# Expert quads in a loop of two instead of four, and the last down columns of a decoder layer in two transfers

## The diff under test

The loop body now has two quads. Quad 0 stands ahead of the loop, quads 1 to 6 are three turns of it, and quad 7 stands behind it; the trip count is set accordingly and read on TensorE within the first quad. The 14 narrow dummies in the loop are gone. The four narrow ones in the last quad become one dummy of 512 columns, and two more of that width stand after the last quad's transposes. The last 512 down columns come as two transfers of 256 columns; each has a semaphore, a PSUM bank, a copy on VectorE and a way back to the tokens of its own. Their products with the first half of the hidden values are made ahead of the wait for the chunk of the first 512 columns, as those of the other half were before.

```diff
-    WARM_LOOP, WARM_LAST = 14, 4
+    WARM_UP, WARM_DOWN = 1, 2
...
-    BODY_QUADS = 4
-    BODIES, BODY_CHUNKS = QUADS // BODY_QUADS, BODY_QUADS * MOE_CHUNKS
+    PAIR_CHUNKS = 2 * MOE_CHUNKS
...
-    LAST_QUAD = BODY_QUADS - 1
+    LAST_QUAD = 1
...
+        y1_last = sb("y1_last", [P, 512], F32, slot_at[3])
...
+        LAST_Y1 = (SC[1][:, 0:CW], PT[0][:, 0:CW])
...
+                elif c == GU_CHUNKS + 2:
+                    sp.dma_start(slots[s][:].rearrange("p (e d) -> p e d", e=QE), wd_v[1, :, e0:e0 + QE, 0:512])\
+                        .then_inc(last_in[c], 16)
                 else:
-                    half = c - GU_CHUNKS - 2
-                    sp.dma_start(slots[s][:].rearrange("p (e d) -> p e d", e=QE),
-                                 wd_v[1, :, e0:e0 + QE, half * 512:(half + 1) * 512]).then_inc(last_in[c], 16)
+                    for i in range(2):
+                        cols = slice(512 + i * CW, 512 + (i + 1) * CW)
+                        sp.dma_start(slots[s][:, i * QE * CW:(i + 1) * QE * CW].rearrange("p (e d) -> p e d", e=QE),
+                                     wd_v[1, :, e0:e0 + QE, cols]).then_inc(last_cols_in[i], 16)
...
-            LAST = LAST_QUAD * MOE_CHUNKS
-            for i in range(SLOTS, LAST):
+            for i in range(SLOTS, SLOTS + MOE_CHUNKS):
                 sp.wait_ge(chunk_used, user_before(i))
-                load_whole(i, 0)
+                load_whole(i, 2)
 
             sp.wait_ge(trips_set, 1)
-            turns = sp.value_load(trips[0:1, 0:1], min_val=BODIES - 1, max_val=BODIES * ROUNDS - 1)
-            with sp.Fori(0, turns) as turn:
-                for i in range(LAST, LAST + BODY_CHUNKS):
-                    sp.wait_ge(chunk_used, turn * BODY_CHUNKS + user_before(i))
-                    load_whole(i % BODY_CHUNKS, (turn + i // BODY_CHUNKS) % BODIES)
+            more = sp.value_load(trips[0:1, 0:1], min_val=ROUND_PAIRS - 2, max_val=ROUND_PAIRS * ROUNDS - 2)
+            with sp.Fori(0, more) as turn:
+                for i in range(SLOTS + MOE_CHUNKS, SLOTS + MOE_CHUNKS + PAIR_CHUNKS):
+                    sp.wait_ge(chunk_used, turn * PAIR_CHUNKS + user_before(i))
+                    load_whole(i, (turn * 2 + i // MOE_CHUNKS) % QUADS)
             for c in range(MOE_CHUNKS):
-                sp.wait_ge(chunk_used, turns * BODY_CHUNKS + user_before(LAST + c))
+                sp.wait_ge(chunk_used, more * PAIR_CHUNKS + user_before(3 * MOE_CHUNKS + c))
                 load_last(c)
...
-            for q in range(LAST_QUAD):
-                expert_quad(q)
+            expert_quad(0)
             act.wait_ge(trips_set, 1)
-            turns = act.value_load(trips[0:1, 0:1], min_val=BODIES - 1, max_val=BODIES * ROUNDS - 1)
-            with act.Fori(0, turns) as turn:
-                for q in range(LAST_QUAD, LAST_QUAD + BODY_QUADS):
-                    expert_quad(turn * BODY_QUADS + q)
-            expert_quad(turns * BODY_QUADS + LAST_QUAD, GU_CHUNKS - 2)
+            more = act.value_load(trips[0:1, 0:1], min_val=ROUND_PAIRS - 2, max_val=ROUND_PAIRS * ROUNDS - 2)
+            with act.Fori(0, more + 1) as turn:
+                expert_quad(turn * 2 + 1)
+                expert_quad(turn * 2 + 2)
+            expert_quad(more * 2 + 3, GU_CHUNKS - 2)
...
-            dve.tensor_scalar(trips[:], nover[:], float(BODIES), float(BODIES - 1), ALU.mult, ALU.add).then_inc(trips_set, 1)
+            dve.tensor_scalar(trips[:], nover[:], float(ROUND_PAIRS), float(ROUND_PAIRS - 2), ALU.mult, ALU.add).then_inc(trips_set, 1)
...
@@ -1228,24 +1228,27 @@
 
                 if next_experts is not None:
                     one_hots(next_experts)
+                if next_experts is None:
+                    return
                 dve.wait_ge(chunk_used, n * MOE_CHUNKS + MOE_CHUNKS)
                 dve.tensor_copy(y1_sb[:], SC[1][:]).then_inc(y_dve, 1)
...
+            more = dve.value_load(trips[0:1, 0:1], min_val=ROUND_PAIRS - 2, max_val=ROUND_PAIRS * ROUNDS - 2)
+            with dve.Fori(0, more + 1) as turn:
+                quads = [(turn * 2 + i) % QUADS for i in range(1, 4)]
+                for i in range(2):
+                    expert_quad(turn * 2 + i + 1, experts_of(quads[i]), experts_of(quads[i + 1]))
+            expert_quad(more * 2 + 3, experts_of(QUADS - 1), up=LAST_UP)
+
+            for i in range(2):
+                dve.wait_ge(y1_part_ps, i + 1)
+                dve.tensor_copy(y1_last[:, i * CW:(i + 1) * CW], LAST_Y1[i]).then_inc(y1_part_sb, 1)
...
+
+            def warm_wide(bank, times):
+
+                for _ in range(times):
+                    pe.matmul(bank[:].rearrange("p (n q) -> p n q", n=4), ident[:],
+                              ident[:].unsqueeze(1).broadcast_to([P, 4, P]), start=True, stop=True)
...
                         if q == LAST_QUAD and kh and j:
-                            warm(SC[0], WARM_LAST)
+                            warm_wide(SC[0], WARM_UP)
...
-            def down_columns(half):
-
-                s = slot_of_chunk(LAST_QUAD * MOE_CHUNKS + GU_CHUNKS + 2 + half)
+            def down_first_columns():
+
+                s = slot_of_chunk(LAST_QUAD * MOE_CHUNKS + GU_CHUNKS + 2)
                 for e in range(QE):
-                    op = down_product(half, 1, e, slots[s][:, e * 512:(e + 1) * 512])
-                    if half == 1 and e % 2 == 1:
-                        op.then_inc(chunk_used, 1)
+                    op = down_product(0, 1, e, slots[s][:, e * 512:(e + 1) * 512])
                 return op
+
+            def down_last_columns(i, kt):
+
+                for e in range(QE):
+                    c = LAST_QUAD * MOE_CHUNKS + GU_CHUNKS + (3 if kt else e // 2)
+                    col = (i * QE + e) * CW if kt else e % 2 * D + 512 + i * CW
+                    op = pe.matmul(LAST_Y1[i][e * WIN:(e + 1) * WIN], hidT[:, kt, e * WIN:(e + 1) * WIN],
+                                   slots[slot_of_chunk(c)][:, col:col + CW], start=kt == 0, stop=kt == KF - 1)
+                return op
+
+            def back_last_columns(t, i):
+
+                return pe.matmul(ACC[t][1][:, i * CW:(i + 1) * CW], selwT[:, t * P:(t + 1) * P],
+                                 y1_last[:, i * CW:(i + 1) * CW], start=False, stop=True, skip_group_check=True)
...
             def first_quad():
 
                 gate_up_by_columns(0, 0, first_in, PJ[0][:, FE:2 * FE])
+                pe.wait_ge(trips_set, 1)
+                more = pe.value_load(trips[0:1, 0:1], min_val=ROUND_PAIRS - 2, max_val=ROUND_PAIRS * ROUNDS - 2)
                 transposes(0, hid_halves)
...
-            def whole_quad(q, n, body):
-
-                gate_up_whole(q, n, body)
+                return more
+
+            def whole_quad(q, n, arrived):
+
+                gate_up_whole(q, n, arrived)
                 transposes(n, hid_by_rows)
                 pe.wait_ge(hidT_sb, n + 1)
                 for c in range(GU_CHUNKS, MOE_CHUNKS):
                     i = q * MOE_CHUNKS + c
-                    pe.wait_ge(moe_in[slot_of_chunk(i)], landed(i, body))
+                    pe.wait_ge(moe_in[slot_of_chunk(i)], arrived)
...
@@ -1681,35 +1705,35 @@
 
                 gate_up_by_columns(LAST_QUAD, n, last_in, LAST_UP)
                 transposes(n, hid_halves)
+                warm_wide(PJ[0], WARM_DOWN)
                 pe.wait_ge(hidT_sb, n + 1)
                 for c in range(GU_CHUNKS, GU_CHUNKS + 2):
                     pe.wait_ge(last_in[c], 32)
                 down_pairs(LAST_QUAD, 0, 0)
                 pe.wait_ge(selT_sb, n + 1)
-                down_pairs(LAST_QUAD, 1, 0)
+                for i in range(2):
+                    down_last_columns(i, 0)
                 pe.wait_ge(last_in[GU_CHUNKS + 2], 16)
-                down_columns(0).then_inc(y0_ps, 1)
+                down_first_columns().then_inc(y0_ps, 1)
+                pe.wait_ge(last_cols_in[0], 16)
+                down_last_columns(0, 1).then_inc(y1_part_ps, 1)
                 pe.wait_ge(y_act, n + 1)
                 back_to_tokens(0, 0)
-                pe.wait_ge(last_in[GU_CHUNKS + 3], 16)
-                down_columns(1)
                 back_to_tokens(1, 0)
-                pe.wait_ge(y_dve, n + 1)
-                for t in range(TT):
-                    back_to_tokens(t, 1)
-
-            first_quad()
-            for q in range(1, LAST_QUAD):
-                whole_quad(q, q, 0)
-            pe.wait_ge(trips_set, 1)
-            turns = pe.value_load(trips[0:1, 0:1], min_val=BODIES - 1, max_val=BODIES * ROUNDS - 1)
-            with pe.Fori(0, turns) as turn:
-                whole_quad(LAST_QUAD, turn * BODY_QUADS + LAST_QUAD, turn)
-                for q in range(LAST_QUAD):
-                    if q == LAST_QUAD - 1:
-                        warm(PJ[0], WARM_LOOP)
-                    whole_quad(q, turn * BODY_QUADS + (BODY_QUADS + q), turn + 1)
-            last_quad(turns * BODY_QUADS + LAST_QUAD)
+                pe.wait_ge(last_cols_in[1], 16)
```

(48 more changed lines are left out.)

## What the kernel has to compute

```python
def rmsnorm(x, g):
    xf = x.astype(jnp.float32)
    y = xf * lax.rsqrt(jnp.mean(xf * xf, axis=-1, keepdims=True) + RMS_EPS)
    return (y * g.astype(jnp.float32)).astype(x.dtype)
...
def hier_moe(h, w_grp, b_grp, w_exp, b_exp, w_gate, w_up, w_down):
...
    combine = (jax.nn.one_hot(g_idx[:, 0], N_GROUPS, dtype=jnp.float32)[:, :, None]
               * w_in_group[:, None, :]).astype(h.dtype)
    out = jnp.zeros((n, D), h.dtype)
    for g in range(N_GROUPS):
        hid = (jax.nn.silu(jnp.einsum('nd,edf->nef', hf, w_gate[g]))
               * jnp.einsum('nd,edf->nef', hf, w_up[g]) * combine[:, g, :, None])
        out = out + jnp.einsum('nef,efd->nd', hid, w_down[g])
    return out.reshape(B, T, D)
...

    for l in range(DEPTH):                                # DEPTH = 1
        h = rmsnorm(x, mix_norm_g[l])
        ...                                               # two gated attentions, merged
        x = x + merged @ mix_out_w[l]
        x = x + cross_attention(...)
        x = x + hier_moe(rmsnorm(x, ffn_norm_g[l]), ...)
    return rmsnorm(x, final_norm_g)
```

## The kernel as it stood

| | |
|---|---|
| median of 3 runs | 451.15 us (450.29 to 452.39) |
| the profiled execution | 450.17 us |
| its span | 448.2 us |
| mean granted TensorE clock | 0.97 |
| TensorE busy | 409.5 us, 91% of the span |
| chain that ended last | TensorE 72%, DMA 12%, SyncE's queue 9% |
| bytes moved | 139.62 MB, mean 312 GB/s |

### One profiled run, no edit

The page is one execution under the profiler, slowest core; times in us unless marked ns, Lnnn a source line. Parts: engine busy times, 40 slices in busy tenths (PEclk is TensorE's granted clock), DMA queues, the critical chain, the costliest instruction groups (busy, mean ns, idle before and its releaser), DMA issues.

```text
span 448.2 us, 8018 instructions
## 1 busy us (share of the span) xinstructions
PE 409.5 (91%) x3286; PEld 310.3 (69%) x3286; DVE 189.2 (42%) x352; ACT 156.5 (35%) x303; POOL 39.0 (9%) x80
## 2 busy tenths in 40 slices
PE   7999999999999999999999989989869838978974
PEld 6999999899999999999898634434333413622621
DVE  3674766776558945745555311221211202102103
ACT  5734564656439635475727210000000000001013
POOL 4010232323100000000400200000000000000000
PEclk9999999999999999999999999999998959969988
DMA  7978875666783677795499999999999999999973
GB/s 234 294 208 267 260 246 183 214 226 202 255 268 125 223 266 250 222 348 182 150 358 368 377 424 422 421 420 420 420 420 422 420 424 420 421 418 409 409 305 140
DMA packets 56233, 139.62 MB, mean 312 GB/s; under 512 B 5350, under 2 KB 39174, under 8 KB 46982
## 3 DMA queue, kind: packets, MB, share of 16 engines
q1 hardware_dynamic: 55840, 138.31, 83.0%
q10 hardware_dynamic: 358, 0.80, 0.5%
HBM read 138.06 MB, written 1.05 MB: 310 GB/s over the span
## 4 chain that ended last, share of the span: by engine, by line
PE 72%; DMA 12%; SPq 9%; ACT 2%; issue 1%; DVE 1%; POOLq 0%; POOL 0%; DVEq 0%; ACTq 0%
PE proj L1291 13%; PE proj L1292 13%; PE proj L1293 13%; PE proj L1578 7%; DMA moe_pair<-in_expert_w_up_dram 6%; SPq L387 6%; PE score L1601 5%; PE score L1533 4%; DMA moe_pair<-in_expert_w_down_dram 4%; SPq L379 2%; PE attno L1635 2%; PE proj L1559 2%; PE attno L1371 1%; PE probt L1291 1%; PE probt L1293 1%
## 5 line engine op out<-in xcount | busy, mean ns | idle before, releaser
L872 DVE TENSOR_TENSOR w_lo<-w_raw,w_hi 128x1024 fp32r<-128x1024 f32 x64 | 78.5, 1231 | 41.0 <-ACT w_hi L622 40.7
L622 ACT ACTIVATE w_hi<-w_raw 128x1024 fp32r<-128x1024 f32 x64 | 67.8, 1060 | 36.5 <-PE proj L1293 18.1
L1291 PE MATMUL proj<-hT_hi,w_hi 128*128 128x256 f32 x232 | 67.5, 291 | 1.8 <-DVE hT_lo L863 1.5
L1292 PE MATMUL proj<-hT_lo,w_hi 128*128 128x256 f32 x232 | 65.6, 283 | 0.0
L1293 PE MATMUL proj<-hT_hi,w_lo 128*128 128x256 f32 x232 | 65.6, 283 | 0.0
L1578 PE MATMUL proj<-moe_pair,moe_x 128*32 128x512 f32 x384 | 50.7, 675 | 15.9 <-DMA moe_pair<-in_expert_w_up_dram 15.9
L1211 DVE TENSOR_TENSOR moe_x<-score,gains_moe 128x256 f32<-128x256 f32 x32 | 13.6, 425 | 93.8 <-PE score L1533 93.8
L815 ACT ACTIVATE hid<-proj 128x256 f32<-128x256 f32 x8 | 3.1, 385 | 138.8 <-PE proj L1578 115.5
L1291 PEld LDWEIGHTS proj<-hT_hi,w_hi 128*128 128x128 f32 x232 | 44.4, 191 | 5.5 <-issue 3.6
L1292 PEld LDWEIGHTS proj<-hT_lo,w_hi 128*128 128x128 f32 x232 | 44.4, 192 | 0.0
L1293 PEld LDWEIGHTS proj<-hT_hi,w_lo 128*128 128x128 f32 x232 | 44.4, 191 | 0.0
(11 more groups left out here) (281 smaller groups left out, 782.0 us busy)
## 6 DMA issues: line engine op xcount, KB each, us to landing
moe_pair<-in_expert_w_down_dram SPq DMA_DIRECT2D x26, 1024.0 KB, 26.1
moe_pair<-in_expert_w_gate_dram SPq DMA_DIRECT2D x24, 1024.0 KB, 19.0
moe_pair<-in_expert_w_up_dram SPq DMA_DIRECT2D x24, 1024.0 KB, 21.0
w_raw<-in_w_in_dram SPq DMA_DIRECT2D x33, 512.0 KB, 4.5
moe_pair<-in_expert_w_gate_dram SPq DMA_DIRECT2D x16, 512.0 KB, 10.9
moe_pair<-in_expert_w_up_dram SPq DMA_DIRECT2D x16, 512.0 KB, 11.4
moe_pair<-in_expert_w_down_dram SPq DMA_DIRECT2D x12, 512.0 KB, 7.0
w_raw<-in_xattn_wkv_dram SPq DMA_DIRECT2D x8, 512.0 KB, 3.9
```

Source lines behind the costliest of these rows:

```text
L622: act.activation(w_hi[g % NS][:], w_raw[:, g % NW], ACT.Copy).then_inc(hi_done, 1)
L872: dve.tensor_tensor(w_lo[g % NS][:], w_raw[:, g % NW], w_hi[g % NS][:].bitcast(F32), ALU.subtract)\
L1291: pe.matmul(ps, a[0], b[0], start=start, stop=False, skip_group_check=True)
L1292: pe.matmul(ps, a[0], b[1], start=False, stop=False, skip_group_check=True)
```

## On the chip

The edit hardly moved the run time (-0.47%).

The changed kernel takes 448.25 us (median of 11 runs) against 450.6 us for the kernel before (11 runs). The ratio is 0.9953, with a 95% interval from 0.9937 to 0.9969. By that ratio it is 2.1 us less (0.0047 x 450.6); the two medians lie 2.35 us apart. The profiled execution has a span of 446.3 us, 1.9 us less than before.

What follows compares the result with a forecast made beforehand. The prediction took the weight stream to bound the kernel from about 250 to 434 us, so only the tail counted: its last squares move from 441.19 to about 440.1, 1.0 us less, giving 450.1 us, range 448.5 to 452.0.

Steps and rivals of the forecast that it cites:

- The step that failed: Expert quads: loop shape, trip count read and lost narrow dummies count as 0 while costing under TensorE's 2.23 us of slack.
- the clock of 0.50: Last quad's first 24 down records: 4.28 us at mostly this clock, against 2.73 us at the full clock.
- the cap: Last quad's down products: first 512 columns land at 434.6 us, so their records end at 435.5 instead of 436.36.
- the forecast 0.9: Last quad's down products: us gained with two wide dummies filling most of the idle stretch, capped by the data landing.
- the 435.5 that the sum gave: Last quad: columns 0 to 511 land at 434.6 us, their eight records need 0.91 us and end then.
- 0.6 us from rows of 1 KB: Split last down columns: 309 GB/s when full against 378 for 2 KB rows, so the second half lands near 437.8 us.
- The sum for this part: Tail after 437.8 us: 0.45 us products, 0.4 us copy, two half-width ways back; squares at about 440.1 against 441.19.
- The strongest way to a slower time: Three short-loop turns delay TensorE or SyncE over 1 us each, giving 454 us; slower by over 0.5% had chance 0.10.
- the forecast gain: Whole kernel: 1.0 us less, 0.2%, all from the tail; chance 0.73 of staying within 0.5%, 0.17 of faster.

## Looking back

### Why the prediction was wrong: TensorE's code comes through the DMA engines that bring the weights

**The main cause.** The gain of 2.1 us (a ratio of 0.9953, 450.6 to 448.25 us) comes from TensorE's shorter program, not from the dummies or the split. With TensorE's loop changed alone the kernel took 448.57 us (ratio 0.9962, interval 0.9950 to 0.9974). With TensorE's old straight form put back among short loops of the other engines it took 450.31 us (0.9991, interval 0.9974 to 1.0009), as long as before.

The way from the code to the time is read from the traces. While the weights stream in, the 16 DMA engines are busy without a gap (a share of 1.01 or more from 260 to 430 us), and the profile counts packets of instructions of 16 KB on them too (26 with 0.43 MB, 0.4% of the 16 engines' time before). The kernel before, with TensorE's code written out for eight quads, has 26 such packets, 10 of them from 250 to 434 us. With a loop body of two quads, turned three times, it is 21, and 5 in that stretch. With them the last weights land earlier: columns 0 to 511 were issued at 416.3 us before and at 416.4 after, and landed at 434.6 and 433.3. The late part is small: before, when that chunk was complete, all but 0.15 MB of the 1.05 MB behind it had moved already; with TensorE's loop changed alone 0.35 MB were left. This reads as a transfer that waits for a few DMA engines behind the others, in a stream that as a whole is not slow. Six small copies of 17 KB, added to the kernel with the short loops, brought the old time back (449.93 us, ratio 0.9998) and left 0.05 MB there, with the packets of the first about one every 0.3 us; six of 16 KB, where the 32 packets of the first came within 1.4 us, did not (447.96 us, ratio 0.9954).

**The step that failed: the loop's shape was counted as 0.** It was priced by TensorE alone: TensorE waits 2.23 us for weights ahead of the last quad's down products, so whatever costs it less than that seemed free. That is right for TensorE's own time and misses what its program does to the stream it waits for. The loop alone took 447.95 us (ratio 0.9950, interval 0.9930 to 0.9970), the whole gain. The row that shows it stood on the page of before, among the DMA queues: "q8 instruction: 26, 0.43, 0.4%". A share of 0.4% of 16 engines looks like nothing. If the five packets saved, 80 KB, all come through one DMA engine, which carries a sixteenth of the 420 GB/s, they are worth 80 KB / 26 GB/s = 3.1 us there; this is an estimate from those rows, and the trace doesn't tell which DMA engine carries what. The landings moved by less, 18.3 to 16.9 us and 19.2 to 18.2 us after issue with the loop alone.

**The clock was seen rightly, but the wrong part was credited.** The prediction said that the clock of 0.50 during the down products costs, that two wide dummies hold it, and that the cap is the landing of the next chunk. The dummies alone did hold the clock at 1.00 and gave 1.1 us (449.37 us, ratio 0.9976, interval 0.9961 to 0.9991), close to the forecast 0.9. But with the short loop they have nothing left to do. Before, TensorE stood idle for 2.2 us, the clock was at 0.86 from 431 to 432 us and at 0.50 behind it, and 24 down records took 4.28 us. With the loop alone the weights come after 0.95 us of idle time, the clock stays at 1.00, and the same 24 records take 1.92 + 1.06 us of work and 0.67 us of waiting, 3.66 us from start to end. The changed kernel without the two dummies took 448.2 us (0.9952, interval 0.9932 to 0.9973), as fast as with them. In the two profiled executions the gain of the loop alone divides like this: the down products begin 0.90 us earlier (431.18 against 432.08), and their 24 records end 0.62 us sooner after that, together the 1.5 us between the spans (448.2 and 446.7 us). So earlier landings pay twice, by the start and by keeping the clock up.

**The cap was taken as fixed.** The prediction let the columns 0 to 511 land at 434.6 us after the change as before it. They landed at 433.3, and the copy behind them began at 434.50 instead of the 435.5 that the sum gave. That is the other microsecond.

**The split was sized wrongly in both directions.** The prediction feared 0.6 us from rows of 1 KB, with the last half landing near 437.8 us. It landed at 436.1, the same as the whole last chunk when the split was undone, so the short rows cost nothing in that landing. And the earlier start gained nothing: behind the copy TensorE is the limit, without a wait from 435.34 us to 439.82, since two down groups and the ways back have to be done in either form. From the copy to the last squares on the chain it took 4.93 us with the split and 4.77 without. With the split undone the kernel took 448.21 us, the same within noise. The sum for this part was also incomplete. The terms named behind 437.8 us (0.45, 0.4 and two ways back of half width, 0.86 in all) give 439.5 and not 440.1; the changed kernel has four ways back of half width, and took 2.17 us from the last half's products (437.26) to those squares (439.43), near the 2.3 us that the sum used.

**What held, and what was luck.** The strongest way to a slower time, that turns of the loop make TensorE or the stream late, did not come: with its 14 narrow dummies gone and three turns, TensorE began its last quad at 416.33 us, 0.17 us ahead of before. The direction was right, but most of the forecast gain was put down to the dummies, which the changed kernel doesn't need. And the miss of the range by 0.25 us is partly bad luck with the base: the prediction started from the median of three runs, 451.15 us, and eleven gave 450.6. The measured ratio applied to 451.15 us would be 449.0, inside the range, and the mechanism would be just as wrong.

**What stays open.** The trace doesn't show which DMA engine is behind, nor whether all instruction packets use the same one, so the 3.1 us of the estimate and the 0.8 to 1.3 us in the landing of columns 0 to 511 are not reconciled. That some DMA engines were behind is read from the 0.15 and 0.35 MB, each from one profiled execution, and with all loops short, the split and the wide dummies left out, it was 0.21 MB. The 17-row copies show that so little traffic can cost 2 us, but not that the packets of instructions act in the same way: with the copies the delay was in the issue of the last transfers already (418.7 against 416.3 us), and with the long code it came between issue and landing. In two of the three traces with TensorE's long code, though not in that of the kernel before, TensorE also stood 1.0 and 1.5 us for nothing that the profile shows ahead of its last up products; this came some 8 us after the last transfers had been issued, so it doesn't explain their landing.

### What to carry to other kernels

Where the DMA engines are busy to the end of a stream (here a share of 1.01 from 260 to 430 us), count everything that goes through them, the kernel's own instructions included: a shorter loop body for TensorE (21 instruction packets instead of 26) was worth 1.7 us here, the wide dummies alone 1.1, and the split nothing that could be measured. Look at the number of packets that a small side transfer makes: here one of 17 rows made 18 and cost time, and one of 16 rows made 32 and cost none. And before adding dummies to hold the clock, ask what ends the idle time in which it falls: here the clock stayed at 1.00 without them once the data came after 0.95 to 1.55 us of waiting instead of 2.23.

### What the runs showed of the hardware that was not expected

- 80 KB of instruction packets less (26 packets to 21, 0.4% to 0.3% of the DMA engines' time over the span) went with 1.7 to 2.3 us less in a kernel of 450 us.
- Six copies of 17 KB in 17 rows cost about 2 us, and six of 16 KB in 16 rows nothing.
- When the chunk of columns 0 to 511 was complete, most of the 1.05 MB behind it had moved too: all but 0.14 to 0.20 MB with TensorE's long code, all but 0.21 to 0.37 MB with the short one, and all but 0.05 MB with the 17-row copies (kernels without the split).
- TensorE's clock stayed at 1.00 over 0.95 to 1.55 us of waiting in front of the last down products, and was at 0.50 behind a wait of 2.23 us, in the kernels without wide dummies there.
- From issue to landing the chunk of columns 0 to 511 took 17.6 to 18.3 us in the three traces with TensorE's long code, and 16.8 to 17.2 us in the seven with the short one. The whole last chunk took 19.1 to 19.7 us with the long code, and 18.2 to 18.6 us with the short one.
- In two of the three traces with the long code TensorE stood 1.0 and 1.5 us with nothing in the profile to wait for; in none of the seven with the short code.
